# Attention with ScalarE's exponential of the next unit ahead of the present unit's copies

**Profile.** The page is one execution under the profiler, slowest core; times in us unless marked ns, Lnnn a source line. Parts: engine busy times, 40 slices in busy tenths (PEclk is TensorE's granted clock), DMA queues, the critical chain, the costliest instruction groups (busy, mean ns, idle before and its releaser), DMA issues.

```text
span 3496.2 us, 48461 instructions
## 1 busy us (share of the span) xinstructions
PE 3165.2 (91%) x17405; PEld 2498.9 (71%) x17405; DVE 2193.0 (63%) x5408; ACT 1080.8 (31%) x1531; POOL 983.8 (28%) x945
## 2 busy tenths in 40 slices
PE   8997889897999937658999999999999999999997
PEld 4445667654878726657889878888788788788885
DVE  2112333333589879976888877777677777544544
ACT  2224555511233318962222222122122222222221
POOL 0000000000022220003333356566566656322222
PEclk9998999998999969998999999999999999999998
DMA  5212101112211103678777789999999999765665
GB/s 190 83 64 99 36 9 37 36 42 75 69 60 66 49 9 97 193 248 292 260 252 257 259 314 365 360 376 376 349 372 381 363 357 379 264 249 219 255 231 196
DMA packets 332029, 715.63 MB, mean 205 GB/s; under 512 B 73536, under 2 KB 166976, under 8 KB 330432
## 3 DMA queue, kind: packets, MB, share of 16 engines
q0 software_dynamic: 110592, 402.70, 31.2%
q1 hardware_dynamic: 214224, 299.95, 24.8%
q10 hardware_dynamic: 7024, 10.51, 0.8%
HBM read 633.91 MB, written 75.50 MB: 203 GB/s over the span
## 4 chain that ended last, share of the span: by engine, by line
PE 50%; DVE 2%; DMA 2%; issue 0%; ACT 0%; POOL 0%; ACTq 0%; DVEq 0%
PE psum L1735 23%; PE psum L1719 22%; PE psum L1762 5%; DMA w<-scr_g 1%; DVE res L1909 1%; DVE res L1898 1%; DMA v_ring<-v_rows,eidT 0%; DVE u_lo L1866 0%; DMA rows<-scr_rows 0%; DVE w_lo L1883 0%; DMA res<-u_rows,eid 0%; POOL v_ring L1703 0%; DVE v_lo L1888 0%; ACT u_hi L1797 0%; DVE w L1874 0%
## 5 line engine op out<-in xcount | busy, mean ns | idle before, releaser
L1703 POOL DMA_INDIRECT v_ring<-v_rows,eidT x384 | 441.9, 1151 | 618.7 <-PE psum L1762 510.1
L1719 PE MATMUL psum<-hn_hi_e,u_hi 128*128 128x320 f32 x1792 | 558.9, 312 | 26.3 <-DVE w L1878 16.7
L1719 PE MATMUL psum<-hn_lo_e,u_hi 128*128 128x320 f32 x1792 | 558.2, 312 | 0.0
L1719 PE MATMUL psum<-hn_hi_e,u_lo 128*128 128x320 f32 x1792 | 557.3, 311 | 0.0
L1735 PE MATMUL psum<-v_hi,w_hi 128*128 128x512 f32 x1280 | 511.4, 400 | 20.8 <-DVE res L1898 9.9
L1898 DVE TENSOR_TENSOR res<-psum,res 128x512 f32<-128x512 f32 x640 | 432.4, 687 | 121.9 <-PE psum L1735 121.6
L1735 PE MATMUL psum<-v_hi,w_lo 128*128 128x512 f32 x1280 | 501.2, 392 | 0.0
L1735 PE MATMUL psum<-v_lo,w_hi 128*128 128x512 f32 x1280 | 501.2, 392 | 0.0
L1696 POOL DMA_INDIRECT res<-u_rows,eid x288 | 337.1, 1171 | 338.6 <-DVE dots L1909 279.6
L1909 DVE CUSTOM_DVE_ANT_0 res<-res,rows 128x1024 f32<-128x1024 f32 x288 | 349.9, 1220 | 56.5 <-DMA res<-u_rows,eid 46.6
L1803 ACT ACTIVATE psum<-psum 128x640 f32<-128x640 f32 x112 | 77.1, 688 | 938.3 <-PE psum L1719 938.3
(11 more groups left out here) (244 smaller groups left out, 4701.9 us busy)
## 6 DMA issues: line engine op xcount, KB each, us to landing
v_raw<-v_rows SPq DMA_DIRECT2D x128, 512.0 KB, 7.0
u_raw<-uT SPq DMA_DIRECT2D x112, 512.0 KB, 6.4
w<-scr_g SPq DMA_DIRECT2D x128, 320.0 KB, 4.5
scr_g<-gates SPq DMA_DIRECT2D x4, 8192.0 KB, 30.6
scr_m<-st_m SPq DMA_DIRECT2D x8, 1024.0 KB, 4.1
w_raw<-in_w_pq SPq DMA_DIRECT2D x8, 1024.0 KB, 6.1
u_raw_r<-uT SPq DMA_DIRECT2D x16, 512.0 KB, 3.5
scr_g<-gates SPq DMA_DIRECT2D x1, 7680.0 KB, 30.8
```

Of the source, the lines that this page charges most:

```text
L1703: pool.indirect_dma_start(v_ring[:, m % V_RING, :], None, core.i["v_rows"], bass.IndirectOffsetOnAxis(eidT[:, m // P, t:t + 1], 0)).then_i ...
L1719: last = nc.tensor.matmul(ps[:, a, 0:COLS], x[:, c, j, :], y[:, j, a * COLS:(a + 1) * COLS], start=m == 0, stop=m == len(terms) - 1)
```

**Old kernel.**

| | before |
| --- | --- |
| time, median of 3 runs | 3494.95 us (3494.56 to 3501.12) |
| the profiled execution | 3497.98 us, span 3496.2 us |
| TensorE busy | 3165.2 us, 91% |
| VectorE busy | 2193.0 us, 63% |
| ScalarE busy | 1080.8 us, 31% |
| granted TensorE clock, mean | 0.971 |
| TensorE busy, 340 to 500 us, in stretches of 40 us | 35.54, 35.96, 34.82, 37.76 us |
| ScalarE busy, the same stretches | 23.70, 22.95, 23.09, 23.87 us |

**Task.**

```python
hn = rmsnorm(h, g_mix[l])
proj = hn @ w_in[l]
# heads 0..7, width 64: three dilated causal windows, merged by their log-denominators
o_i, lse_i = dilated_window_attention(qa, ka, va, window, dilation)
o_a = einsum('pbsh,pbshe->bshe', softmax(lses), outs)
# heads 8..15, width 96 (64 + 32 rotary): dense causal attention, query blocks of 128
sc = jnp.einsum('bqhe,bkhe->bhqk', qblk, k) * scale
p = jax.nn.softmax(jnp.where(kpos <= qpos, sc, NEG_INF), axis=-1)
o = jnp.einsum('bhqk,bkhe->bqhe', p, vf)
h = h + mixed @ w_out[l]
h = h + peer(rmsnorm(h, g_ffn[l]), w_pq[l], sub_keys[l], u_emb[l], v_emb[l])
return rmsnorm(h, g_final)
```

**Change tried.** In ScalarE's list the exponential of unit x + 1 is issued ahead of the copies of unit x's turned blocks, and no longer behind them. The other engines' lists and all semaphores are as they were.

```diff
 
                         if x == 0:
                             exp(it, 0)
+                        if x + 1 < N:
+                            exp(it, x + 1)
                         for n in of_unit[x]:
                             copy_fill(act, it, n)
-                        if x + 1 < N:
-                            exp(it, x + 1)
```

**After the run.** Slower: a run takes 0.55% more time than it did.

| | before | with the change |
| --- | --- | --- |
| time, median | 3497.63 us (3494.56 to 3501.12, 4 runs) | 3518.14 us (3515.22 to 3521.12, 4 runs) |
| the profiled execution's span | 3496.2 us | 3513.4 us |
| TensorE, ScalarE busy | 3165.2, 1080.8 us | 3167.4, 1073.8 us |
| one iteration of the dense heads at full clock | 50.35 us | 52.21 us |

The ratio is 1.0055, interval 1.0043 to 1.0066: the change makes the kernel slower by 15 to 23 us. The direction was forecast, the size was not: 3518.14 us lies outside the forecast 3499 to 3513.

What follows compares the result with a forecast made beforehand. The prediction took TensorE to bound attention. It summed 1.25 + 0.5 - 0.3 = 1.45 us for each of 8 iterations, 11.6 us, took 11, and forecast 3506 us, range 3499 to 3513.

Steps and rivals of the forecast that it cites:

- The direction: Whole kernel: slower by over 0.2%, chance 0.76; within 0.2% had 0.19, faster by over 0.2% had 0.05.
- That the exponential of large units would not start earlier: Large units: VectorE's mask already bounds the next unit's exponential, so it stays and the copies go about 1.2 us later.
- Plus 1.25 us at the change of heads: After unit 6: the second head's q waits for the banks of unit 6's copies, 1.25 us later to the next scores.
- Plus 0.5 us at the end: End of each iteration: unit 15's turn waits for its second bank until unit 14's copies are done, 0.5 us more.
- Minus 0.3 us at the start: Start of each iteration: unit 0's copy of 0.28 us no longer stands ahead of exponential 1, already masked; 0.3 us less.
- later copies free in all other units: Other units: copies about 1.2 us later mostly cost nothing, as TensorE has a product with V and 1.9 us of scores.

Runs made afterwards that it cites:

- in the second: The changed kernel run again with no edit, against the kernel before the change: 3516.69 us against 3499.95 us, ratio 1.0055 (1.0041 to 1.0069).

**Why the prediction had the direction right and the size wrong.**

**The main cause.** A unit is one head with one block of 128 queries; an iteration of the loop has sixteen, and the second head's q and k are turned ahead of unit 8's scores, just after unit 6's probabilities. The mask of the next unit is not ready when the present unit's blocks have been turned. ScalarE's list is worked in order, so the exponential in front mostly moves ScalarE's idle time: its waits for the mask grew from 12.9 to 155.9 us over attention, and its waits for turned blocks shrank from 126.6 to 3.4 us. The copies, formerly done in that time, start later: unit 6's 2.78 us after the start of its turn, where it was 0.64 us. That costs clearly only where TensorE has no other work ahead: 1.35 us at the change of heads and 0.55 us at the end of each iteration. With the new order kept away from these two places the kernel took 3498.89 us against 3499.12 us before, ratio 1.0 (0.999 to 1.001); the whole change gave 3518.14 against 3497.63 us. With the new order at the change of heads alone it took 3518.64 us against 3499.12, of which the waits are 10.8 us.

The Trainium skill, "PSUM — Partial Sum Buffer", section "Engine vs sequencer instructions", says that ScalarE's queue is strictly first in, first out. The trace agrees: ScalarE stood idle for 1.83 us ahead of unit 7's exponential, the last 1.0 us or so with turned blocks of unit 6 in their banks.

**That the exponential of large units would not start earlier: right.** It starts 1.63 us after the start of the turn of the unit before it in both kernels (unit 15: 603.55 to 605.18 before, 663.86 to 665.49 with the change).

**Plus 1.25 us at the change of heads: the right place, too small.** Measured on the run that moves this one exponential alone, TensorE comes to the second head's q 1.41 us later (21.80 us into the iteration, 20.39 before) and regains 0.06 us afterwards: 1.35 us. The wait there was described as a wait for two PSUM banks that delays q's copies. The banks are the smaller part. With q turned into two free banks the changed order still cost 0.87 us on the way from unit 7's exponential to the next scores (4.14 us against 3.27 us with the old order), because unit 6's copies stand in ScalarE's queue ahead of those of q and k, and ScalarE did all of them without a pause; 0.48 us of the 1.35 comes only with the shared banks.

**Plus 0.5 us at the end: about right as a wait.** With that exponential alone moved, the second part of an iteration grew from 29.96 to 30.51 us. The kernel's time grew by 0.6 us, at most by 4.2, where eight such waits are 4.4; so its price in time is not shown.

**Minus 0.3 us at the start, and later copies free in all other units: the step that failed.** The forecast let the copies start about 1.2 us later and called that free, as TensorE has a product and scores ahead. They start 1.7 us later (unit 4) to 2.1 us later (unit 6), measured from the start of their unit's turn. Unit 2's turn did come earlier, 7.37 us into the iteration instead of 7.60, a gain of 0.23 us; unit 5's and unit 6's turns (14.69 us against 14.85, 18.21 against 18.34) kept 0.16 and 0.13 of it. Unit 5's turn needs the banks of unit 4's copies and, with the change, starts right behind the first of them (start, duration, engine and line; PEld loads the weights of the turn):

```profile
634.35 0.74 ACT L686 ACTIVATE pT_m<-psum 128x512 f32<-128x512 f32 x2
635.04 0.64 PEld L656 LDWEIGHTS psum<-ident,pr_m 128*128 128x128 f32 x6 [0.49 <-issue]
```

That the loss in the larger units is such waits for banks is read from this order; no run took them away. The second half of an iteration even lost 0.10 us (30.06 us against 29.96) in the kernel that kept the new order away from the two costly places. So this step brought 0.03 us in all, where 0.3 was forecast.

**The sum.** 1.35 + 0.55 - 0.13 + 0.10 is 1.87 us, and the whole change measures 1.86 (50.35 to 52.21). The forecast had 1.45. Eight iterations make 15.0 us instead of 11.6, of which the forecast took 11. The measured time lies 12.1 us above the forecast 3506: 2.7 us because the forecast started from 3494.95 us, where the kernel before has 3497.63 with a fourth run; 4.0 us by the waits; and about 5.5 us that the waits do not give.

**What stays open.** The times say 15 to 23 us in the first comparison and 14 to 24 us in the second, middle near 19. The waits, 15.0 us, fill the lower edge; whether some 3 or 4 us more are real was not settled. The traces narrow it. From the first turn of attention to the first one behind it the kernel before took 415.02 us, and two executions with the change 431.36 and 430.46: 16.3 and 15.4 us more, little above the waits. What else sets those executions apart lies outside attention, where the program is the same in all kernels: 295.9 and 298.6 us ahead of it against 298.8, and 2786.1 and 2785.7 us behind it against 2782.4, a part that took 2780.8 to 2788.4 us in the traces of the other variants. But both are among the quicker executions of the changed kernel. Falls of TensorE's granted clock after the new idle time are the candidate for the others: with the one exponential at the change of heads moved, two of eight such places ran on at half clock for some time, at 2.8 and 7.2 us each. The two traces of the full change show none there, only beginnings of an iteration at half clock (about 1.1 us each, two beyond the first of each call of `attend`), of which the kernel before had one. No run removed the falls while it kept the waits. The range forecast had no term for the clock at all.

**What to carry to other kernels.**

In an engine's in-order list put first what is ready first: an instruction ahead of its data makes the engine idle in front of work that it could have done. Judge a reordering by the places where the pattern breaks (end of a loop, change of heads), for in the regular part slack hid it here; and price a delayed copy by both things that hang on it, the buffer that it frees and the instructions queued behind it. When a wait for one product is counted as the possible gain, look first at whether that product's own input was there.

**What the runs showed of the hardware that was not expected.**

A single idle stretch of 1.24 us, with further gaps of 0.34 and 0.73 us close behind, was in two cases of eight followed by a fall of the granted TensorE clock from 1.00 to 0.50. A turn of eight blocks took 1.91 us there against 1.04, and the stretch from 598 to 606 us was all at 0.50 though TensorE was busy for 7.85 of its 8 us. The same gaps in the two traces of the full change were followed by no fall, so a fall can follow them and need not. Executions of the kernel with that one exponential moved lie from 3508.24 us (mean clock 0.972) to 3525.44 us (0.966).

The beginning of an iteration, where TensorE has been idle for about 0.9 us, ran at half clock in some executions too: q's first turn took 1.6 to 1.9 us there against 1.05. Beyond the first iteration of each call this was so in one of six places before, in two of six in each trace of the full change, and in three of six with the old order and q in other banks, the kernel with the shortest iteration.
